# Attention loop of an encoder block on eight cores: the second half of each K/V generation group placed directly behind the first scores of its iteration

### Which function is being tuned?

```
q = rms_norm((rms_norm(c_q, q_norm_g) @ w_uq).reshape(B, S, N_HEADS, QK_DIM), q_head_g)
kv = (rms_norm(c_kv, kv_norm_g) @ w_ukv).reshape(B, S, N_HEADS, QK_NOPE + V_DIM)
k_nope, v = kv[..., :QK_NOPE], kv[..., QK_NOPE:]
...
s = jnp.einsum('bqhd,bkhd->bhqk', q_blk, k).astype(jnp.float32) * scale
p = jax.nn.softmax(s, axis=-1).astype(v.dtype)
return jnp.einsum('bhqk,bkhd->bqhd', p, v)
```

### What was edited?

In the iteration of a group, `make_2` is issued by PE directly behind `scores(n + 3)`, ahead of the two `values_1`; before, it stood behind them. Nothing is added or removed. The streams of ACT, DVE, POOL and SP are the same as before, row for row, the copies among them. 124 groups are in the loop; the first four stand ahead of it and are unchanged.

```diff
             if n + 3 < N_ALL:
                 scores(n + 3)
+            if n in GEN_AT:
+                make_2(*GEN_AT[n])
             if n > 0:
                 values_1(n - 2)
                 values_1(n - 1)
-            if n in GEN_AT:
-                make_2(*GEN_AT[n])
             if n + 4 < N_ALL:
                 scores(n + 4)
```

### What does the profiler show before the change?

One profiled execution on the slowest core, in us unless ns is written; L12 is line 12 of the kernel. 1 busy time (PEld: TensorE's weight loads), 2 busy tenths in 40 slices (PEclk: granted clock), 3 DMA queues, 4 the chain that ended last, 5 costly groups with the idle time before them and its releaser, 6 DMA issues.

```text
span 2861.6 us, 58710 instructions; the slowest of 8 cores (2841.6 to 2861.6 us)
## 1 busy us (share of the span) xinstructions
PE 2525.0 (88%) x19562; PEld 1249.5 (44%) x19562; DVE 2023.9 (71%) x1789; ACT 1650.3 (58%) x1815; POOL 484.5 (17%) x431
## 2 busy tenths in 40 slices
PE   3876777999999999999999999798599989989989
PEld 1332235555454554545455454344244434444434
DVE  3766685999999999999999999745111157734871
ACT  2753573888888888888888888632011124412430
POOL 3632170000000000000000000024222223421440
PEclk9998897999999999999999999899799999999999
DMA  8853102000000000000000003110733234574645
GB/s 137 128 131 126 41 1 52 18 16 16 11 16 11 17 15 13 17 11 15 13 17 17 11 15 68 29 50 1 103 30 30 44 82 55 72 113 86 74 65 120
DMA packets 152138, 134.75 MB, mean 47 GB/s; under 512 B 42672, under 2 KB 131888, under 8 KB 151600
## 3 DMA queue, kind: packets, MB, share of 16 engines
q0 software_dynamic: 100480, 66.89, 18.3%
q1 hardware_dynamic: 51376, 64.11, 7.8%
HBM read 159.57 MB, written 13.11 MB: 60 GB/s over the span
## 4 chain that ended last, share of the span: by engine, by line
PE 44%; DVE 36%; issue 10%; DMA 5%; ACT 4%; POOL 1%; DVEq 1%; SPq 0%; ACTq 0%; POOLq 0%
DVE big L1222 27%; PE psum L319 25%; DVE big L1213 5%; PE psum L949 5%; ACT big L959 4%; DMA big<-wup 2%; PE psum L689 2%; PE psum L709 2%; PE psum L693 2%; PE psum L691 2%; PE psum L718 2%; DVE big L1306 1%; DMA big<-wC 1%; DVE big L1416 1%; DMA big<-posp 1%
## 5 line engine op out<-in xcount | busy, mean ns | idle before, releaser
L959 ACT ACTIVATE big<-psum,big 128x1024 bf16<-128x1024 f32 (+3 forms) x1143 | 1197.5, 1113 | 353.6 <-PE psum L319 281.9
L319 PE MATMUL psum<-big 128*128 128x512 bf16 (+3 forms) x5510 | 1049.1, 346 | 222.8 <-ACT big L959 47.9
L1222 DVE TENSOR_TENSOR big<-big 128x2048 f32<-128x2048 bf16 (+4 forms) x558 | 1195.6, 2145 | 65.7 <-ACT big L959 13.3
L319 PEld LDWEIGHTS psum<-big 128*128 128x128 bf16 x5510 | 464.5, 99 | 795.1 <-issue 316.6
L959 ACT ACTIVATE big<-psum 128x1024 bf16<-128x1024 f32 (+7 forms) x461 | 318.3, 713 | 587.6 <-PE psum L319 428.0
L689 PE MATMUL psum<-big 64*128 64x512 bf16 x1024 | 386.4, 377 | 38.9 <-DVE big L1416 25.6
L1222 DVE TENSOR_TENSOR big<-psum,big 128x512 f32<-128x512 f32 (+2 forms) x170 | 96.2, 600 | 416.0 <-ACT big L959 228.3
L690 PE MATMUL psum<-big 64*128 64x512 bf16 x1024 | 389.6, 380 | 0.0
L692 PE MATMUL psum<-big 64*128 64x512 bf16 x1024 | 386.4, 377 | 0.0
L694 PE MATMUL psum<-big 64*128 64x512 bf16 x1024 | 386.3, 377 | 0.0
L693 PE MATMUL psum<-big 64*128 64x512 bf16 x1024 | 385.8, 377 | 0.0
(11 more groups left out here) (97 smaller groups left out, 2262.2 us busy)
## 6 DMA issues: line engine op xcount, KB each, us to landing
big<-wup POOLq DMA_DIRECT2D x44, 512.0 KB, 6.3
big<-big SPq DMA_DIRECT2D x320, 64.0 KB, 2.0
big<-xkv POOLq DMA_DIRECT2D x12, 1024.0 KB, 18.7
big<-wdn POOLq DMA_DIRECT2D x16, 704.0 KB, 8.8
big<-xkv SPq DMA_DIRECT2D x4, 2048.0 KB, 9.5
big<-xq SPq DMA_DIRECT2D x4, 2048.0 KB, 17.9
out<-big SPq DMA_DIRECT2D x16, 512.0 KB, 8.0
xn_keep<-big SPq DMA_DIRECT2D x4, 1024.0 KB, 10.1
```

Of the source, the lines that this page charges most:

```text
L319: inst = e.matmul(out, lhsT=l, rhs=rh, start=(i == 0), stop=(i == len(pairs) - 1))
L959: return e.activation(out=out, in_=in_, func=func, **kw)
L1222: return e.tensor_tensor(out=out, in0=in0, in1=in1, op=op)
```

### How long did it take before?

| what | value |
|---|---|
| median of 3 runs (lowest, highest) | 2862.02 us (2859.27, 3147.2) |
| the profiled execution | 2863.1 us |
| its slowest core, first to last instruction (core 2) | 2861.6 us |
| all cores, spans | 2841.6 to 2861.6 us |
| busy share of the span: PE, DVE, ACT, POOL | 88%, 71%, 58%, 17% |
| V copies of the attention on core 2, start of the first and of the last | 470.7 and 1740.7 us |

### What was predicted before the run?

DVE's unbroken row of additions was taken as the bound, with make_2 on the path only at 26 DVE waits. -6.0 - 4.5 + 1.7 = -8.8 us gave 2853.2 us, range 2847 to 2861.

### Did it help?

New time over old: 0.9965, so close to no change.

| | before | after |
|---|---|---|
| median of 17 runs each | 2858.44 us | 2850.71 us |
| the profiled execution | 2863.1 us | 2848.8 us |
| its slowest core's span | 2861.6 us (core 2) | 2847.3 us (core 1) |
| V copies of the attention, first start to last start | 1270.0 us | 1261.2 us |
| the same, mean of the 8 cores | 1269.7 us | 1260.7 us |

The ratio of the times is 0.9965, with a 95% interval of 0.9952 to 0.9978: of 2858 us that is 10 us less, between 6 and 14. The forecast was 2853.2 us, 8.8 us less. In some executions of any kernel here the cores of a die get a lower clock and take longer: medians of more than one run have these in, while ratios, intervals and all other times are without them.

A forecast was written before the change was run, and what follows sets the result against it.

The forecast's parts named there:

- rival 1: In the long waits an exp or the next bank is late behind the V copy; nothing won, 2862 us; chance 0.14.
- Rival 3: Low clock stretches at block turns, 1.7 us each; nine more make it slower, 2867 us; chance 0.04.
- rival 4: ACT's waits for make_2 count after all at the other 98 groups: 42 us more won, 2811 us; chance 0.03.
- Rival 2: make_2 at its new place waits for make_1, 0.23 us a group; win 5.2 us, 2858.5 us; chance 0.07.
- part 5: Costs of the move: later values_1 costs nothing; make_2 waiting for make_1's halves 0 to 0.23 us a group, taken as 0.
- Part 1: Size of the move: make_2 begins 0.43 us sooner, the time of two pairs of 512-column matmuls in values_1.
- Part 2: DVE's fourteen long waits at first groups of blocks 1 to 14: each 0.43 us shorter, 6.0 us in all.
- Part 3: Block 0: period falls from 5.57 to 5.20 us, DVE becoming the bound; 4.5 us won in all.
- Part 4: The other 98 groups: worth nothing; ACT's waits for make_2 shrink, its waits for DVE gain about as much.
- Part 6: Granted clock at block turns: one more low stretch, costing 1.7 us, with bounds of -3.4 and +5.

The follow-up runs named there:

- a3: make_2 moved only at the 98 groups outside block 0 and the fourteen first groups, against the kernel before: first to last V copy 1269.5 us against 1269.7.
- a2: make_2 moved only at the first group of each of blocks 1 to 14, against the kernel before: first to last V copy 1267.6 us against 1269.7.
- c1: Changed kernel with make_2 directly behind make_1, ahead of the scores, at all groups: first to last V copy 1264.5 us against 1260.7; 2862.44 us, one run.
- b2: Changed kernel with DVE's V copy behind the addition at seven odd blocks' first groups: 2841.74 us, ratio to before 0.9917; first to last V copy 1247.2 us against 1260.7.
- d3: Changed kernel with softmax sums at 64b + 88 and fourteen V copies behind the addition: 2872.99 us, ratio to before 1.0016; first to last V copy 1283.6 us.

### Why was the prediction right, and where it was not?

**The outcome.** 8.8 us less was forecast and 10 (6 to 14) measured; the loop distance says 9.0. Rivals 1, 3 and 4 are out: something was won, it wasn't given back, and the 98 other groups gave 0.2 us (a3), not 42. Rival 2 is out because no group in the loop was held; its price comes under part 5.

**Part 1 and 2, the fourteen waits: right.** 4.73 to 4.30 and 2.27 to 1.84, each 0.43 us, with the next wait unchanged. The even seven fell to 1.83 or 1.84 us each, 3.0 us in all. In the sum of 41.2 us the other seven hide theirs behind one more low turn: 39.1 us + 1.7 is 40.8, and 41.2 was measured. Alone (a2, less its low turns) the part was worth 4.8 of the 6.0 us; that kernel also has the most low turns of all, so its correction is the largest. By the times between odd turns it is 7 x 0.7 = 5 us. The waits came down as forecast; of what they lose, up to 1 us may not reach the loop distance.

**Part 3, block 0: right.** The period of 5.20 us came as worked out, with DVE as the bound. The block is 4.7 us shorter (88.85 to 84.16 us, from its first DVE row, a cast at L1425, to that of the next block) where 4.5 was forecast. One bound was never priced: PE's own 24 pairs make 5.18 us of a period (see c1). It was luck that this lies just under DVE's 5.20.

**Part 4, the other groups: right that they are worth nothing, wrong on where ACT's waits go.** The step said that the waits for L749 would lose tens of microseconds, as they did, "and its waits for DVE gain about as much". Those gained 0.4 us in the blocks 1 to 14, and 2.2 us in a3 for 42 lost. 12 us went into waits for scores, and most of the rest into exps that overlap less and gaps too short for a row. It cost the forecast nothing, since DVE's row of additions was the cover in either case. Of the 139.3 us of the earlier trace rows, 22.3 are one wait at the entry to the loop, which no part of the change could shorten.

**Part 5, the hold between the halves: right at nought, with a wrong upper bound.** The row kept its 0.9 us in 4. But the bound of 0.23 us a group, and the price of rival 2, took the idle time of a row for the cost. c1 showed 0.42 us of PE's issue time. At that price rival 2 would have left 0.01 us of each 0.43, not 0.20, and its time would have been that of rival 1. The Trainium skill ("TensorEngine Tiling (Array Packing)", section "Gotcha 1: PSUM Pressure") says that software must keep different row tiles off one PSUM bank at one time. No run tests whether the semaphore is needed, as all have it. What the traces show is its cost: it holds each of 128 groups in c1, and none of the 124 in the change, where one set of scores lies between the halves.

**Part 6, the clock: right in size, right in count by luck.** 1.7 us a turn was forecast from 4.73 against 3.05 and found again as 4.30 against 2.61 and 3.19 against 1.41 (1.8). One more low turn was forecast and found on core 1, 0.6 more in the mean of the cores. The reason given was wrong: it counted nine of fourteen turns as open to a low stretch, but only the seven odd ones ever fell, so with five low there were two to gain and five to lose. Rival 3, with nine more, could not have come about this way. The sum of the upper bound slipped as well: three more than five low turns give 2856.6, not 2858. The count ran from 2.0 to 6.5 over twelve kernels, and why one odd turn falls low and another does not was not settled. The rows ahead of a turn do not tell it. These are the windows ahead of and behind the turns to block 1 and to block 3 in b2:

```profile
552.00:555.40 3.40, 1.10 (x10) 0.49 (x9) 3.30 (x4) 3.33 (x4) 0.00 (x0) 1.00 0.00 0
555.50:558.90 3.40, 3.40 (x22) 1.60 (x20) 3.19 (x3) 1.44 (x3) 0.00 (x0) 0.58 0.00 0
720.70:724.10 3.40, 1.06 (x10) 0.25 (x6) 3.23 (x4) 3.15 (x5) 0.00 (x0) 1.00 0.00 0
724.20:727.60 3.40, 3.40 (x32) 1.91 (x34) 3.27 (x2) 2.23 (x3) 0.00 (x0) 1.00 0.00 0
```

PE was busy for 1.10 us ahead of the low turn and for 1.06 ahead of the full one, and the change had 1.10 and 1.31.

### What carries over to other kernels?

Price an edit at the places where the bounding engine idles, one by one, and check what is late next; 98 of 124 moves here were worth nothing, though they took 42 us off another engine's waits (a3). Where an engine idles with ready work behind the waiting instruction in its own queue, try reordering that queue: swapping a copy and an addition in seven places gave 8 us, nearly as much as moving the producer in 124 (10), both without the clock's share. Check first who waits for what is put off: in d3 the same swap made PE wait for the copy, and the loop became 23 us longer. When a semaphore hold is priced from a trace, take start to start distances, not the idle time.

### What did the hardware show that was not expected?

- The hold between two halves that accumulate into the same banks costs 0.42 us from start to start (0.63 against 0.216) and shows as 0.23 us of idling.
- The number of turns behind which the granted clock is 0.50 moves with edits elsewhere in the loop, from 2.0 (b2) to 6.5 (a2), at 1.1 to 1.9 us each by the kernel: up to nearly 8 us, about as much as the change itself. A version is compared fairly only with this count beside its time.
- Over twelve kernels and eight cores each, 418 turns fell low, and PE had waited for 2.29 to 2.37 us in one piece ahead of each of them. None of the 672 with a wait of 1.02 us or less fell low. The long wait does not settle it: of the seven at the odd turns 0.5 (a2) to 5 (b2) in the mean stayed full.
